# The first late modulation block computed at the end of the prompt attention, with bias rows in unused partitions

**Trace summary.** The page is one execution under the profiler, slowest core; times in us unless marked ns, Lnnn a source line. Parts: engine busy times, 40 slices in busy tenths (PEclk is TensorE's granted clock), DMA queues, the critical chain, the costliest instruction groups (busy, mean ns, idle before and its releaser), DMA issues.

```text
span 2321.4 us, 30517 instructions
## 1 busy us (share of the span) xinstructions
PE 1966.6 (85%) x10334; PEld 815.8 (35%) x10334; DVE 1645.0 (71%) x3898; ACT 313.1 (13%) x675; POOL 1286.6 (55%) x1562
## 2 busy tenths in 40 slices
PE   5999999898889988988889689999777777777677
PEld 4444445534556677422233123332111111111111
DVE  2898799764655359666666876668788888777752
ACT  1112233431112122111000101000000000000000
POOL 1343243234433325766667666667677777777774
PEclk8999999999999999999999999999999999999999
DMA  9786778698686739999999999999999999999997
GB/s 331 257 282 215 232 252 280 202 370 262 221 281 216 250 117 376 404 406 406 402 404 408 391 385 404 403 402 400 407 403 405 395 400 410 400 408 392 410 410 293
DMA packets 264649, 794.62 MB, mean 342 GB/s; under 512 B 33328, under 2 KB 64788, under 8 KB 263992
## 3 DMA queue, kind: packets, MB, share of 16 engines
q0 software_dynamic: 191008, 680.63, 77.5%
q1 hardware_dynamic: 73504, 112.20, 14.0%
HBM read 781.60 MB, written 11.11 MB: 341 GB/s over the span
## 4 chain that ended last, share of the span: by engine, by line
PE 34%; DMA 30%; POOL 16%; DVE 9%; issue 9%; ACT 1%; POOLq 0%; PEld 0%; SPq 0%; PEldq 0%; DVEq 0%; ACTq 0%
DMA arena<-in_peer_v,arena 24%; POOL arena L1017 16%; PE banks L1042 12%; PE banks L1676 6%; PE banks L1344 3%; DMA arena<-in_cache_v 2%; PE banks L1473 2%; DVE arena L2974 2%; DMA arena<-in_w_ada 2%; DMA arena<-in_peer_u,arena 2%; DVE arena L2189 1%; PE banks L1220 1%; PE banks L1227 1%; DVE arena L2194 1%; PE banks L1141 1%
## 5 line engine op out<-in xcount | busy, mean ns | idle before, releaser
L1676 PE MATMUL banks<-arena 128*32 128x512 f32 x2048 | 925.3, 602 | 249.6 <-DMA arena<-in_peer_v,arena 244.2
L2974 DVE CUSTOM_DVE_ANT_0 arena<-arena,banks 128x1024 f32<-128x1024 f32 x496 | 603.5, 1217 | 306.5 <-DMA arena<-in_peer_u,arena 303.0
L1017 POOL DMA_INDIRECT arena<-in_peer_v,arena x520 | 499.9, 961 | 261.1 <-PE banks L1676 130.3
L1017 POOL DMA_INDIRECT arena<-in_peer_u,arena x520 | 503.0, 967 | 201.0 <-issue 151.1
L1676 PEld LDWEIGHTS banks<-arena 128*32 128x32 f32 x2048 | 181.1, 109 | 910.9 <-DMA arena<-in_peer_v,arena 519.2
L1042 PE MATMUL banks<-arena 128*128 128x128 f32 (+6 forms) x1352 | 350.7, 415 | 9.9 <-DMA arena<-in_peer_wq 3.6
L1745 ACT ACTIVATE arena<-banks 128x512 f32<-128x512 f32 (+12 forms) x360 | 154.5, 429 | 1115.8 <-PE banks L1708 353.5
L993 POOL DMA_DIRECT2D arena<-in_cache_k x256 | 137.8, 538 | 284.3 <-DVE arena L2194 186.7
L993 POOL DMA_DIRECT2D arena<-in_cache_v x256 | 137.7, 538 | 240.2 <-PE banks L1344 182.9
L1042 PEld LDWEIGHTS banks<-arena 128*128 128x128 f32 (+1 forms) x1352 | 215.1, 193 | 147.6 <-issue 129.3
L2189 DVE TENSOR_TENSOR arena<-arena 128x512 f32<-128x512 f32 x256 | 174.9, 683 | 20.5 <-DMA arena<-scratch_queries 18.4
(11 more groups left out here) (307 smaller groups left out, 1609.9 us busy)
## 6 DMA issues: line engine op xcount, KB each, us to landing
arena<-in_cache_k POOLq DMA_DIRECT2D x256, 256.0 KB, 3.6
arena<-in_cache_v POOLq DMA_DIRECT2D x256, 256.0 KB, 4.4
arena<-in_w_ada SPq DMA_DIRECT2D x12, 2048.0 KB, 15.1
arena<-in_w_in SPq DMA_DIRECT2D x10, 2048.0 KB, 12.8
arena<-in_peer_wq SPq DMA_DIRECT2D x16, 1024.0 KB, 17.0
arena<-in_peer_u,arena POOLq DMA_INDIRECT x520, 10.6
arena<-in_peer_v,arena POOLq DMA_INDIRECT x520, 10.6
scratch_gates<-arena SPq DMA_DIRECT2D x16, 256.0 KB, 3.5
```

The costliest lines, as they stand in the source:

```text
L1017: nc.gpsimd.indirect_dma_start(gathered[:, j, :], None, tables[kind[0]][:, :], OFF(ap=index, axis=0)).then_inc(row_in[j], 16)
L1676: ins = mm(acc[u][32 * j:32 * (j + 1), :], spread[:, n % 2, b, :], gathered_row(("v", t, x))[:, 512 * u:512 * (u + 1)], start=x < 4, stop= ...
L2974: release(nc.vector.tensor_tensor_reduce(out=row, in0=row, in1=h2[:, t, :] if x < WIDE_AT else h2_wide, scale=1.0, scalar=0.0, op0=MUL, op ...
```

**Timings so far.**

- time, median of 3 runs: 2320.52 us (2320.48 to 2321.88)
- the profiled execution's own time: 2323.14 us
- its span in the trace: 2321.4 us
- TensorE (PE) busy: 1966.6 us, 85%
- VectorE (DVE) busy: 1645.0 us, 71%
- ScalarE (ACT) busy: 313.1 us, 13%
- weights from `w_ada`: 12 loads of 2048 KB, median 15.1 us from issue to landing

**Task.**

```python
def ada_modulation(c, w_ada, b_ada):
    m = jax.nn.silu(c) @ w_ada + b_ada               # 6 x 1024 columns per sequence
    return jnp.split(m[:, None, :], 6, axis=-1)

def trunk_layer(x, c, shift_prev, wkv_prev, attend, w):
    sh1, sc1, g1, sh2, sc2, g2 = ada_modulation(c, w['w_ada'], w['b_ada'])
    h = x * (1 + sc1) + sh1
    z = h @ w['w_in']
    ...
    a_out, wkv_new = rwkv7_branch(zs_mix, wkv_prev, w)      # low-rank products, recurrence
    b_out = attend(q, k, v, logf)                           # prompt (512 rows) or sample (8 x 4096 past)
    mixed = (jax.nn.sigmoid(gate_a) * (a_out @ w['w_up_a'])
             + jax.nn.sigmoid(gate_b) * (b_out @ w['w_up_b']))
    x1 = layer_norm(DN_ALPHA * x + g1 * (mixed @ w['w_o']), w['ln1_g'], w['ln1_b'])
    h2 = x1 * (1 + sc2) + sh2
    ffn = peer_apply(h2, ...)                               # top-k experts, gathered rows
    y = layer_norm(DN_ALPHA * x1 + g2 * ffn, w['ln2_g'], w['ln2_b'])
```

**Change tried.** Block 0 is computed in FOX, after the last transposes of probabilities and ahead of the last value products; ScalarE copies it at the end of FOX. The bias rows move from the buffer `bmod` (partition 0) to partitions 32 and 64 of the buffer `vs`, of which the sample's values use the first eight. The first two bias rows are loaded early in FOX. The constants of the buffer `const_c` are loaded behind the weights and bias of block 3 and no longer ahead of the weights of block 2. The weights of block 2 no longer wait for the end of FOX.

```diff
--- before.py
+++ after.py
@@ -204,7 +204,7 @@
     ("xt", 2 * NC * C, CHAIN, OUT), ("r_sb", NC * C, CHAIN, CHAIN), ("state", NC * C, CHAIN, CHAIN),
     ("o_t", NC * TT, CHAIN, LATE),
     ("mixed", KD * SPAN, CHAIN, LATE), ("sg", 3 * SPAN, CHAIN, LATE),
-    ("x2", D, NORM, LATE), ("bc", 3 * D, NORM, LATE), ("bmod", 2 * 512, SAMPLE, PRE), ("an_rows", 2 * P, SAMPLE, PRE),
+    ("x2", D, NORM, LATE), ("bc", 3 * D, NORM, LATE), ("an_rows", 2 * P, FOX, PRE),
     ("ln", 2 * D, NORM, LATE), ("x1", NT * D, NORM, LATE), ("h2", 5 * D, NORM, LATE),
     ("key_t", 2 * P, NORM, LATE), ("key_rows", 2 * P, NORM, LATE),
     ("qp", 4 * SPAN, NORM, LATE), ("score_rows", 512, LATE, LATE), ("ta", 2048, OUT, LATE), ("tb", 2048, LATE, LATE),
@@ -301,10 +301,12 @@
             ring(ROWS_OUT[2 * p + 1])
         if 1 <= p <= HEAD_PAIRS:
             ring(f"pt{2 * p - 1}")
+        if p == HEAD_PAIRS:
+            ring("an0")
 
     fixed(7, "lora_s")
     fixed(6, "iclr_s")
-    ring("s_new", "max_t", "max_b", "an0", "an1", *[f"dec{c}" for c in range(NC)], "sum_b", *[f"iclr{c}" for c in range(NC)])
+    ring("s_new", "max_t", "max_b", "an1", *[f"dec{c}" for c in range(NC)], "sum_b", *[f"iclr{c}" for c in range(NC)])
     ring("an2", *[f"gate{c}" for c in range(NC)], "norm", "an3", *[f"nb{j}" for j in range(NT)], "nb_s", "an4", "an5")
     ring(*[f"bonus{c}" for c in range(NC)], "bonus_s", "an6", *[f"svec{i}" for i in range(6)], "an7")
     fixed(6, "vo0")
@@ -481,6 +483,10 @@
         par = buf("par")[:, 0:PAR_ROWS]
         par_more = buf("par")[:, PAR_ROWS:PAR_ROWS + 24]
         one_minus_mu, one_minus_ka = par_more[:, 0:MS], par_more[:, MS:MS + NC]
+
+        def bias_row(j):
+            at = 32 * (1 + j % 2)
+            return buf("vs")[at:at + 1, 0:512]
 
         def param(name, a=0, b=None):
             at, n = PAR[name]
@@ -802,6 +808,13 @@
             store(new_logf_sample.rearrange("l b o h -> (l b o) h"), f[0:8, T:TT])
             sp.wait_ge(stored, OUTPUTS[0])
             sp.sem_inc(proj_stored, 1)
+
+            def mod_bias(j):
+
+                load(bias_row(j), b_ada[:, 2 * D + 512 * j:2 * D + 512 * (j + 1)], bmod_in[j % 2])
+
+            mod_bias(0)
+            mod_bias(1)
             for m in range(16):
                 read(sp, f"gc{m}")
                 load(scratch_g[:, m, 0:T], gate_rows[:, m % 2, :], gates_out[m % 2])
@@ -822,21 +835,13 @@
             read(sp, "gt3")
             load(scratch_g[:, :, T:TT], buf("gate_s").rearrange("p (m b) -> p m b", m=16), gates_out[0])
 
-            sp.wait_ge(phase_end, 3 * (FOX + 1))
-
-            def mod_bias(j):
-
-                load(buf("bmod")[0:1, 512 * (j % 2):512 * (j % 2 + 1)], b_ada[:, 2 * D + 512 * j:2 * D + 512 * (j + 1)],
-                     bmod_in[j % 2])
-
-            mod_bias(0)
-            mod_bias(1)
-            load(buf("const_c"), consts[:, CONST_C:CONST_D], masks_in)
-
             for j in range(8):
                 if j < 6:
                     weights(f"an{j + 2}")
                     mod_bias(j + 2)
+                if j == 1:
+                    sp.wait_ge(phase_end, 3 * (FOX + 1))
+                    load(buf("const_c"), consts[:, CONST_C:CONST_D], masks_in)
                 if j == 2:
                     sp.wait_ge(phase_end, 3 * (SAMPLE + 1))
                     load(buf("wkv"), state_wkv.rearrange("l b h (e i) j -> (l b h e) (i j)", e=2), state_in)
@@ -1069,12 +1074,12 @@
                         ins = mm(o[32 * m:32 * (m + 1), 0:P], c_t[:, k, :], w[:, k, P * m:P * (m + 1)],
                                  start=k == 0, stop=bias is None and k == KD - 1)
                 if bias is not None:
-                    scale = bias // 2 == 2
+                    scale, row = bias // 2 == 2, 32 * (1 + bias % 2)
                     for m in range(4):
-                        ins = mm(o[32 * m:32 * (m + 1), 0:P], ones[0:1, 0:32],
-                                 buf("bmod")[0:1, 512 * (bias % 2) + P * m:512 * (bias % 2) + P * (m + 1)], start=False, stop=not scale)
+                        ins = mm(o[32 * m:32 * (m + 1), 0:P], ones[row:row + 1, 0:32], bias_row(bias)[:, P * m:P * (m + 1)],
+                                 start=False, stop=not scale)
                     for m in range(4 if scale else 0):
-                        ins = mm(o[32 * m:32 * (m + 1), 0:P], ones[0:1, 0:32], ones[0:1, 0:P], start=False, stop=True)
+                        ins = mm(o[32 * m:32 * (m + 1), 0:P], ones[row:row + 1, 0:32], ones[row:row + 1, 0:P], start=False, stop=True)
                 end(ins, job)
 
             def past_sums():
@@ -1189,6 +1194,10 @@
                 for k in range(j // H + 1):
                     ins = turn(o[:, P * k:P * (k + 1)], probs[:, j % 4, P * k:P * (k + 1)])
                 end(ins, f"pt{j}")
+
+            def late_modulations(j):
+                pe.wait_ge(bmod_in[j % 2], 16 * (j // 2 + 1))
+                modulations(f"an{j}", bias=j)
 
             for p in range(HEAD_PAIRS + 2):
                 if p < HEAD_PAIRS:
@@ -1242,12 +1251,10 @@
                     end(ins, job)
                 if 1 <= p <= HEAD_PAIRS:
                     turn_probs(2 * p - 1)
+                if p == HEAD_PAIRS:
+                    late_modulations(0)
             end_phase(pe, FOX)
 
-
-            def late_modulations(j):
-                pe.wait_ge(bmod_in[j % 2], 16 * (j // 2 + 1))
-                modulations(f"an{j}", bias=j)
 
             def head_sums(name, src):
                 for c in range(NC):
@@ -1304,7 +1311,6 @@
                     job = f"{('dec', 'iclr', 'gate')[i]}{c}"
                     end(mm(begin(job)[:, :], w[:, P * c:P * (c + 1)], x[:, 0:T], start=True, stop=True), job)
 
-            late_modulations(0)
             late_modulations(1)
             lora_products(0)
             pe.wait_ge(past_sums_ready, 2)
@@ -1808,6 +1814,12 @@
 
 
             stat = buf("rowstat")
+            def modulations(js):
+                for j in js:
+                    if j >= 2:
+                        act.wait_ge(mod_out[j % 2], 64 * (j // 2))
+                    take(f"an{j}", buf("an_rows")[:, P * (j % 2):P * (j % 2 + 1)], bank(f"an{j}")[:, 0:P])
+
             def probs_turned(j):
 
                 n = P * (j // H + 1)
@@ -1859,15 +1871,10 @@
                 if p >= 2 and (p - 2) % NC == NC - 1:
                     t = (p - 2) // NC
                     take(f"o{t}", b_out[:, :, P * t:P * (t + 1)], bank(f"o{t}")[:, :].rearrange("p (c q) -> p c q", c=NC))
+            modulations(range(1))
             act.wait_ge(proj_stored, 1)
             end_phase(act, FOX)
 
-
-            def modulations(js):
-                for j in js:
-                    if j >= 2:
-                        act.wait_ge(mod_out[j % 2], 64 * (j // 2))
-                    take(f"an{j}", buf("an_rows")[:, P * (j % 2):P * (j % 2 + 1)], bank(f"an{j}")[:, 0:P])
 
             link(fn(shifted_block(12)[0:64, :], shifted_block(12)[0:64, :], ACT.Tanh), signal=lora_ready, at=1)
             link(fn(shifted_block(13), shifted_block(13), ACT.Sigmoid), signal=lora_ready, at=2)
@@ -1882,7 +1889,7 @@
             act.wait_ge(shifted, 1)
             link(fn(buf("scores"), buf("scores"), ACT.Exp))
             link(fn(sm(329, 393), sm(329, 393), ACT.Exp), signal=exps_ready, at=1)
-            modulations(range(2))
+            modulations(range(1, 2))
             for c in range(NC):
                 take(f"dec{c}", sig[:, c, 0:T], bank(f"dec{c}")[:, :], ACT.Sigmoid, bias=param("w0", c, c + 1))
             for c in range(NC):
```

**Estimate beforehand.** The prediction took VectorE's reduction to bound the softmax sum, so the removed block gained zero, while the block in the attention added 1.4 + 0.3 = 1.7 us: 2320.5 + 1.7 = 2322.2 us, range 2318.0 to 2325.5.

**After the run.** The edit hardly moved the run time (+0.35%).

| kernel | time, median | ratio to the kernel before, 95% interval |
|---|---|---|
| before, runs beside the change | 2322.19 us (14 runs) | |
| changed | 2330.87 us (13 runs, 2325.41 to 2335.29) | 1.0035 [1.0024, 1.0046] |

The change made the kernel 0.35% slower, about 8.1 us (0.0035 x 2322). The profiled execution itself took 2325.61 us, next to the lowest of the 13, so its span understates the loss: 2323.9 us against 2321.4.

What follows compares the result with a forecast made beforehand.

Steps and rivals of the forecast that it cites:

- The first late modulation block leaves the phase behind the attention: Start of the next phase: 4.15 us of TensorE leave, so TensorE reaches the softmax sum earlier and waits there for VectorE.
- So gain on the path, zero.: At the softmax sum: VectorE's reduction, ending at 467.04 us, does not depend on the block, so TensorE's earlier arrival gains nothing.
- The block ahead of the last value products and its copy: End of the attention: value products move about 1.4 us, ScalarE's copy adds about 0.3, everything after starts 1.7 us later.
- The constants that might land late: Head-norm product: constants queued behind the fourth block's weights land near 482.2 us, 3.6 us more, 2325.8 us; slower chance 0.13.
- The other side: At the softmax sum: if VectorE did not bind, 4.15 - 1.7 = 2.4 us gained, 2318.1 us, still within 0.2%.

**Why the prediction was wrong.**

The forecast was 2322.2 us, within 0.2% of before; measured were 2330.87 us against 2322.19, 0.35% slower and outside the range of 2318.0 to 2325.5. Some 1.7 us of that distance are the base, a median of three runs at 2320.5 us where fourteen gave 2322.19; the rest is the change.

- **The first late modulation block leaves the phase behind the attention (the sample's softmax and low-rank products, here SAMPLE), and TensorE waits for VectorE at the product that sums the softmax.** Right: TensorE's idle time before it went from none to 2.82 us, and in a second trace 2.76 us. It is less than the 4.15 us that the block took away, because the second block, now the first one there, took 3.29 us and not 1.98. The kernel before had shown this: its first block took 3.64 us and the second, of the same shape, 1.98. The granted clock was 0.50 there (455 to 460 us), and the forecast used both durations without asking why they differ.
- **"So gain on the path, zero."** This step failed. The wait was priced as free. Behind the idle time the granted clock of TensorE was 0.50 from 470 to 475 us, where it was 1.00 before the change, with the engine busy all the time in both. Eight low-rank products as the trace counts them took 7.19 us together where they had taken 3.70, the next modulation block 2.91 us and not 1.96, and the phase became 35.8 us long instead of 30.6: 5.2 us lost that the sum had at zero. This fall of the clock behind the new wait is the main cause of the slower kernel: 5.2 of the 6.8 us that the trace shows lost by the end of that phase. In the measured time of 8.1 us its share is argued and not shown, as the runs do not agree on it (below). The Trainium skill, page "TensorE: Matmul & The Clock Gate", section "HAM oscillation — how this bites in real kernels", describes waits for transfers that put the array back to the half clock, so that the products behind them start slowly. In this the traces agree, with a wait for VectorE in place of one for a transfer: 7.19 us in both traces of the changed kernel, 3.70 us in the two in which added products closed the gap.
- **That the missing work is what does it** is shown in a kernel from which only work was taken away. The kernel before with the products of the first block (block 0) left out, and nothing moved, was slower by 9.1 us (ratio 1.0039 [1.0025, 1.0052]); with two throwaway products in the gap of 1.82 us it was back at 0.9999 [0.9990, 1.0008]. In the changed kernel, the second eight low-rank products put ahead of the wait brought the ratio from 1.0035 to 1.0013 [1.0002, 1.0023], while the same reordering in the kernel before, where TensorE does not wait at the sum, gave 0.9995 [0.9984, 1.0007].
- **The block ahead of the last value products and its copy, 1.4 + 0.3 = 1.7 us.** Right in the trace: the attention's tail went from 17.7 to 19.3 us, 1.6 us, and was 19.3 us in all five traces of kernels with the whole change.
- **The sum.** 1.6 us for the block's place and 5.2 us for the clock make 6.8 us, inside the measured 5.6 to 10.7 us (the interval times 2322). This is a sum from one trace each; it is no proof that every execution lost its time there.
- **The constants that might land late, 3.6 us.** This did not happen. The forecast let them take 15.1 + 3.4 us, and no row stood behind the 3.4; in the trace they were asked for at 463.2 us, landed 9.3 us later, and the head-norm product that needs them began at 483.26 us without a wait for a transfer. With that rival the forecast came to 2325.8 us, above its own range.
- **The moved bias rows and buffers**, on which the forecast put nothing: right, they alone gave 1.0003 [0.9992, 1.0014].
- **The other side, 2.4 us gained if VectorE did not bind.** It did bind: TensorE waited for its reduction.

What stays open. The changed kernel with its gap filled by three throwaway products had the phase at 31.1 us in its trace, yet its time was 1.0033 [1.0013, 1.0053]; with the next block's products done twice it was 30.6 us and 1.0029 [1.0018, 1.0040], or +6.7 us where 2 to 4 were expected. And the block computed once more in the attention, with the work of the phase behind it untouched, cost 7.0 us (1.0030 [1.0019, 1.0041]); in its trace the clock fell in that phase behind a gap of 0.63 us. So of three ways to close the gap in the changed kernel only the reordering gave time back, and a cost of the block's place, beyond the 1.6 us that the trace of the attention's tail shows, is not excluded. The reordered kernel limits it: it has the block at that place, and all moved buffers and loads, and lost 3.0 us, at most 5.3 by its interval. It may be that a gap just closed in one execution stays open in others, as the clock comes up sooner or later in each, while the reordering puts 3.7 us of work (at full clock) ahead of the sum. The mean clock of the executions speaks for it with the three throwaway products (0.9725 against 0.9745 before), and not with the block done twice (0.9741). A trace is one execution of many, and the clock of the others by stretch was not seen, so this stays open.

Traces also differ where nothing was changed. From the scores of the first pair of heads to those of the sixteenth it took 173.1 us in the kernel before and 174.5 in the changed one, but also 174.6 in the two kernels that differ from the one before only behind the attention (the first block's products left out, with and without the throwaway products); so those 1.4 us are not laid to the change.

**What to carry to other kernels.**

Before work is taken off TensorE, look at what it waits for next: where another engine bounds the stretch, the work saved turns into idle time, and the clock can fall for the work behind it, so that less work takes longer. One shape with two durations in the rows of before (here 3.64 and 1.98 us) is a sign that the clock moves in that stretch. Close such a gap with work that is due anyway, by order and with some to spare, and compare the durations of products of one shape on both sides of the wait. A difference of some microseconds in a program whose runs spread over 10 us needs a dozen runs and more than one trace.

**What the runs showed of the hardware.**

- An idle time of TensorE of 2.82, 2.76, 1.82 and, in one trace, 0.63 us at the sum went with a granted clock of half (0.50 from 470 to 475 us beside the first), and eight products of one shape took 7.19, 7.19, 6.52 and 4.77 us instead of 3.70. With idle times of 0.18 and 0.22 us at the same place they took 3.70 us.
- The length of the idle time does not decide alone: in the kernel before with its low-rank products reordered, 1.14 us of idle time behind the sum left the clock at 1.00, and the next block took 1.96 us.
- The lower clock can last while the engine is busy without a pause: from 469.3 to about 478.5 us in the changed kernel, to about 481.6 us in the kernel with block 0's products left out, and in the reordered changed kernel it was 0.50 from 460 to 470 us with TensorE busy all the time, where sixteen products took 9.68 us instead of 5.53.
- Leaving out products that took 3.6 us of TensorE's time made the kernel 9.1 us slower, and adding 1.88 us of useless products made it 9.3 us faster again (0.0040 x 2322).
